# Vectors, x and mem as columns in DRAM, weight transfers issued first, the memory norm applied behind the projections

## What was changed

The host lays the small vectors out as the columns of one 128x256 array, and x and mem as columns of 128x2048, so that the kernel loads them where it uses them and turns nothing with TensorE. SyncE issues the vectors, mem, the first chunk of weights, x and then the rest without waiting; `START` begins with a chunk of `w_mem_kv_2`. The memory is split as `mem * gain`, without its norm; the reciprocal root multiplies the keys and values as they are copied out of PSUM. The norm of x by its own root is taken ahead of the modulation. The relative bias is made by one matmul for eight heads instead of eight, and written to DRAM by a broadcast from eight partitions; the second reading of x (for the residual) lands as columns.

```diff
--- before.py
+++ after.py
@@ -110,7 +110,7 @@
 
 ADA_FIRST, ADA = 4, 12
 IN_A = {}
-START = "aakaakkk"
+START = "kaakakak"
 CHUNKS_A = [("w_ada" if _x == "a" else "w_mem_kv_2", 512 * START[:_i].count(_x), 512, 8) for _i, _x in enumerate(START)]
 for _c in range(10):
     IN_A[_c] = len(CHUNKS_A)
...
@@ -447,15 +449,14 @@
                                  a[name][0, :, c0:c0 + cols].rearrange("(k p) c -> p k c", p=P)).then_inc(done, 16)
 
 
-            sp.dma_start(memN, a["mem_2"][0].rearrange("(t p) f -> p t f", p=P)).then_inc(mem_in, 16)
-            sp.dma_start(xN, a["x"][0].rearrange("(t p) f -> p t f", p=P)).then_inc(x_in, 16)
-
-            sp.wait_ge(cst_in, 48)
-            sp.wait_ge(rows_in, 16 * (len(VEC) + len(VEC2)))
+            sp.dma_start(vec[:, :], a["vectors"]).then_inc(vec_in, 16)
+            sp.dma_start(memT, a["mem_columns"].rearrange("p (k t) -> p k t", t=T)).then_inc(mem_in, 16)
             for n, spec in enumerate(CHUNKS_A):
                 if SLOT_A[n] >= RING:
                     sp.wait_ge(used_a, SLOT_A[n] - RING + 1)
                 load(ring[:, SLOT_A[n] % RING, :], spec, load_a[SLOT_A[n] % RING])
+                if n == 0:
+                    sp.dma_start(xT, a["x_columns"].rearrange("p (k t) -> p k t", t=T)).then_inc(x_in, 16)
 
 
             def moe1_chunk(c, experts, done):
...
@@ -534,17 +535,17 @@
         @block.gpsimd
         def _(pool):
 
-            pool.dma_start(cst[:, :], a["cst"]).then_inc(cst_in, 16)
-            pool.dma_start(rbias[:, :], a["router_bias"][0:1, :].to_broadcast([P, E1])).then_inc(cst_in, 16)
-            pool.dma_start(onehot[0:32, :], a["buckets"]).then_inc(cst_in, 16)
-            pool.wait_ge(bias_staged, 2 * HEADS)
-            pool.dma_start(bias_dram.rearrange("h p c -> p h c"), bias_st).then_inc(bias_out, 16)
+            pool.dma_start(onehot[0:32, :], a["buckets"]).then_inc(tables_in, 16)
+            pool.dma_start(rbias[:, :], a["router_bias"][0:1, :].to_broadcast([P, E1])).then_inc(tables_in, 16)
+            pool.wait_ge(bias_staged, 2)
+            pool.dma_start(bias_dram, bias_st.unsqueeze(1).to_broadcast([HEADS, P, PAD])).then_inc(bias_out, 16)
             pool.wait_ge(bias_out, 16)
+            evacuated(pool, "memkv3_1")
 
             skew = bass.AP(bias_dram.tensor, P - 1, [[PAD - 1, P], [P * PAD, HEADS], [1, T]])
             pool.dma_start(biasT, skew).then_inc(bias_in, 16)
-            evacuated(pool, "av7")
-            pool.dma_start(xN, a["x"][0].rearrange("(t p) f -> p t f", p=P)).then_inc(again_in, 16)
+            evacuated(pool, "in9_1")
+            pool.dma_start(xT, a["x_columns"].rearrange("p (k t) -> p k t", t=T)).then_inc(again_in, 16)
             pool.wait_ge(at_exp, HEADS)
             pool.dma_start(wr1, a["w_router"][0].rearrange("(k p) e -> p k e", p=P)).then_inc(wr1_in, 16)
             evacuated(pool, "route1")
...
@@ -594,26 +595,21 @@
                     act.wait_ge(normed, 2 * n + half + 1)
                     x_high_part(name, half)
 
-            act.wait_ge(rows_zeroed, 1)
-            for table, half in ((VEC, 0), (VEC2, 1)):
-                for name, (r0, n) in table.items():
-                    src = a[name]
-                    if name == "rel_bias":
-                        act.dma_start(vec_rows[r0:r0 + n, half, 0:32], src).then_inc(rows_in, 16)
-                        continue
-                    if name == "conv_w_2":
-                        src = src[0].rearrange("w (k c) -> (w k) c", c=P)
-                    elif len(src.shape) == 1:
-                        src = src.rearrange("(k c) -> k c", c=P)
-                    else:
-                        src = src[0].rearrange("(k c) -> k c", c=P)
-                    act.dma_start(vec_rows[r0:r0 + n, half, :], src).then_inc(rows_in, 16)
-
-            evacuated(act, "vec")
+            act.dma_start(cst[:, :], a["cst"]).then_inc(cst_in, 16)
+            act.wait_ge(vec_in, 16)
             A(csil, vcols("c"), ACT.Silu).then_inc(csil_ready, 1)
-            for dst, nm in ((memT, "memT"), (xT, "xT")):
-                for j in range(4):
-                    copy_out(f"{nm}{j}", dst[:, 2 * j:2 * j + 2, :], full(act, f"{nm}{j}").rearrange("p (k t) -> p k t", t=T))
+            act.wait_ge(mem_in, 16)
+            for k in range(KT):
+                ins = A(PARTS["mem"][0][:, k, :], memT[:, k, :], ACT.Copy, scale=vcol("norm_memkv_g_2", k))
+                if k % 2:
+                    ins.then_inc(x_high, 1)
+            high(0)
+            act.wait_ge(x_in, 16)
+            for j in range(4):
+                A(sq[1][:, 2 * j:2 * j + 2, :], xT[:, 2 * j:2 * j + 2, :], ACT.Square).then_inc(x_squared, 1)
+            copy_out("rel", bias_st[:, 0:T], full(act, "rel")[0:HEADS, 0:T])
+            evacuated(act, "rel")
+            act.sem_inc(bias_staged, 1)
 
             def rms_act(n):
                 act.wait_ge(mean_ready, n + 1)
...
@@ -622,36 +618,33 @@
                 A(rstd_of(n), rstd_of(n), ACT.Exp, scale=-0.5).then_inc(rstd_ready, 1)
 
             rms_act(0)
-            rms_act(1)
 
             def ada_copy(n):
                 if n >= 2:
                     act.wait_ge(mod_full, n - 1)
                 copy_out(f"ada{n}", ada_rows[n % 2])
 
-            for i, x in enumerate(START):
-                g = START[:i].count(x)
-                if x == "a":
-                    ada_copy(g)
-                    continue
-                if g == 0:
-                    normed_high("mem", 0)
-                    high(0)
-                high(g + 1)
-                for j in range(2):
-                    nm = f"memkv{g}_{j}"
-                    if g < 2:
-                        copy_out(nm, memK[:, 4 * g + 2 * j:4 * g + 2 * j + 2, :], full(act, nm).rearrange("p (k t) -> p k t", t=T))
-                    else:
-                        copy_out(nm, memV[:, j, 512 * (g - 2):512 * (g - 1)])
-                if g == 0:
-                    act.wait_ge(bias_staged, HEADS)
-                for h in (2 * g, 2 * g + 1):
-                    ps = full(act, f"rel{h}")
-                    frees(A(bias_st[:, h, 0:T], ps[:, 0:T], ACT.Copy), f"rel{h}")
-                    evacuated(act, f"rel{h}")
-                    act.sem_inc(bias_staged, 1)
+            def mem_values(g, j):
+
+                nm = f"memkv{g}_{j}"
+                if g == 2 and j == 0:
+                    act.wait_ge(mem_rstd_ready, 1)
+                frees(A(memV[:, j, 512 * (g - 2):512 * (g - 1)], full(act, nm), ACT.Copy, scale=mem_rstd[:, j:j + 1]), nm)
+
+            ada_copy(0)
+            ada_copy(1)
+            high(1)
+            high(2)
+            rms_act(1)
+            ada_copy(2)
+            high(3)
+            mem_values(2, 0)
+            high(4)
+            mem_values(2, 1)
+            ada_copy(3)
+            mem_values(3, 0)
             normed_high("h1", 1)
+            mem_values(3, 1)
             for c in range(6):
                 high(5 + c)
                 for j in range(2):
...
@@ -711,8 +704,6 @@
                 if half == 0:
                     high(16)
                 x_high_part("merged", half)
-            for j in range(4):
-                copy_out(f"again{j}", xT[:, 2 * j:2 * j + 2, :], full(act, f"again{j}").rearrange("p (k t) -> p k t", t=T))
             high(17)
             rms_act(2)
             for k in range(KT):
...
@@ -930,20 +921,13 @@
                     dve.wait_ge(x_high, 4 * PART_AT[name] + q // 2 + 1)
                     V.tensor_tensor(lo[:, k, :], WHOLE_X[name][:, k, :], hi[:, k, :].bitcast(F32), ALU.subtract).then_inc(x_low, 1)
 
-            V.memset(vec_rows, 0.0).then_inc(rows_zeroed, 1)
-            ps = full(dve, "vec")
-            frees(V.tensor_copy(vec[:, :], ps[:, 0:256]), "vec")
-            evacuated(dve, "vec")
+            dve.wait_ge(vec_in, 16)
+            dve.wait_ge(cst_in, 16)
+            V.memset(bias_st[:, T:PAD], NEG).then_inc(bias_staged, 1)
             dve.wait_ge(csil_ready, 1)
-            dve.wait_ge(cst_in, 48)
             for k in range(KT):
                 ins = V.tensor_scalar(cs32[:, k, :], ones[:, 0:32], csil[:, k:k + 1], None, ALU.mult)
             ins.then_inc(cs32_ready, 1)
-            for h in range(HEADS):
-                ins = V.tensor_scalar(relb[0:32, h, :], ones[0:32, :], vcol("rel_bias", h)[0:32, :], None, ALU.mult)
-            ins.then_inc(relb_ready, 1)
-            for h in range(HEADS):
-                V.memset(bias_st[:, h, T:PAD], NEG).then_inc(bias_staged, 1)
 
             g_sq, g_both = small[:, 32:40], small[:, 40:48]
             step(V.tensor_tensor(g_both, vcols("final_g"), vcols("norm_mix_g_2"), ALU.mult))
...
@@ -966,34 +950,53 @@
                 evacuated(dve, name)
                 dve.sem_inc(mean_ready, 1)
 
-            def scaled(n, dst, src, gain, shift=None):
+            def scaled(n, dst, src, gain):
                 dve.wait_ge(rstd_ready, n + 1)
                 for k in range(KT):
```

(192 more changed lines are left out.)

## What the kernel has to compute

```python
mod = jax.nn.silu(c) @ w_ada[l] + b_ada[l]                 # 1024 -> 6144
shift1, scale1, gate1, shift2, scale2, gate2 = jnp.split(mod, N_MOD, axis=-1)
h = modulate(rms_norm(x, norm1_g[l]), shift1, scale1)
proj = h @ w_in[l]                                         # 1024 -> 5120
...                                                        # attention, MoE of 64 experts
# second layer
m = rmsnorm(mem, norm_memkv_g)                             # 256 x 1024
kv = (m @ w_kv).reshape(b, ml, 2, MEM_HEADS, MEM_HEAD_DIM) # 1024 -> 2048, keys then values
k, v = kv[:, :, 0], kv[:, :, 1]
...                                                        # convolution, MLA, memory attention, MoE of 16 experts
```

## The kernel as it stood

| | |
|---|---|
| time, median of 3 runs | 1822.7 us (1820.4 to 1822.73) |
| profiled execution, span | 1824.4 us |
| TensorE matmuls busy | 1535.6 us (84%) |
| VectorE, ScalarE busy | 608.8 us (33%), 473.7 us (26%) |
| HBM read, mean rate | 533.40 MB, 294 GB/s |
| chain that ended last | PE 68%, DMA 14%, DMA queue of SyncE 9%, DVE 4% |

### Its profile

The page is one execution under the profiler, slowest core; times in us unless marked ns, Lnnn a source line. Parts: engine busy times, 40 slices in busy tenths (PEclk is TensorE's granted clock), DMA queues, the critical chain, the costliest instruction groups (busy, mean ns, idle before and its releaser), DMA issues.

```text
span 1824.4 us, 24698 instructions
## 1 busy us (share of the span) xinstructions
PE 1535.6 (84%) x9696; PEld 985.5 (54%) x9696; DVE 608.8 (33%) x1351; ACT 473.7 (26%) x733; POOL 6.8 (0%) x13
## 2 busy tenths in 40 slices
PE   5999999889999999999969899988775656666566
PEld 4878888755555555555549788888721211211112
DVE  4523666533332323333362574564320100100001
ACT  4434786201111111111143434534210000000001
POOL 0000000000000000000000000000000000000000
PEclk8999999989999999999989899999888987878877
DMA  9588524559999999999924244353459999999994
GB/s 328 189 309 287 203 95 161 225 204 403 390 404 388 403 390 405 403 391 403 375 81 150 93 139 139 139 186 139 185 220 415 417 422 412 421 420 413 422 415 187
DMA packets 124808, 536.91 MB, mean 294 GB/s; under 512 B 9680, under 2 KB 12939, under 8 KB 82123
## 3 DMA queue, kind: packets, MB, share of 16 engines
q1 hardware_dynamic: 123184, 531.14, 73.6%
q0 software_dynamic: 1248, 4.82, 0.8%
q10 hardware_dynamic: 314, 0.09, 0.0%
HBM read 533.40 MB, written 2.62 MB: 294 GB/s over the span
## 4 chain that ended last, share of the span: by engine, by line
PE 68%; DMA 14%; SPq 9%; DVE 4%; issue 2%; ACT 2%; ACTq 0%; DVEq 0%; PEldq 0%
PE psum L1591 22%; PE psum L1917 13%; DMA ring<-in_w_exp_up_dram 10%; SPq L509 9%; PE psum L1950 7%; PE psum L1889 4%; PE psum L1880 4%; DMA ring<-in_w_exp_down_dram 3%; PE psum L1598 2%; PE psum L2205 2%; PE psum L1673 1%; PE psum L1930 1%; PE psum L1618 1%; PE psum L1607 1%; DVE ring_r L924 1%
## 5 line engine op out<-in xcount | busy, mean ns | idle before, releaser
L1591 PE MATMUL psum<-arena_r,ring_r 128*128 128x256 f32 x3360 | 420.5, 287 | 39.4 <-DVE arena_r L931 28.8
L1591 PEld LDWEIGHTS psum<-arena_r,ring_r 128*128 128x128 f32 x3360 | 411.1, 194 | 50.2 <-issue 36.4
L1917 PE MATMUL psum<-ring,arena 128*64 128x512 f32 x1088 | 241.0, 595 | 0.2 <-DVE arena L1272 0.2
L2205 PE MATMUL psum<-ring,arena 128*32 128x512 f32 x1024 | 159.5, 760 | 96.2 <-DMA ring<-in_w_exp_up_dram 93.6
L924 DVE TENSOR_TENSOR ring_r<-ring,ring_r 128x1024 fp32r<-128x1024 f32 x156 | 181.8, 1221 | 129.9 <-ACT ring_r L584 128.7
L584 ACT ACTIVATE ring_r<-ring 128x1024 fp32r<-128x1024 f32 x156 | 153.4, 1049 | 70.3 <-DMA ring<-in_w_in_dram 38.0
L1917 PEld LDWEIGHTS psum<-ring,arena 128*64 128x64 f32 x1088 | 75.0, 137 | 136.8 <-issue 136.0
L2223 PE MATMUL psum<-ring,arena 128*32 128x512 f32 x512 | 89.4, 834 | 66.2 <-DMA ring<-in_w_exp_down_dram 63.1
L2205 PEld LDWEIGHTS psum<-ring,arena 128*32 128x32 f32 x1024 | 32.2, 125 | 208.1 <-DMA ring<-in_w_exp_up_dram 145.6
L1950 PE MATMUL psum<-ring,arena 128*64 128x512 f32 x544 | 124.2, 598 | 0.0
L1536 DVE TENSOR_TENSOR arena<-arena,psum 128x256 f32<-128x256 f32 x16 | 6.7, 421 | 271.9 <-ACT arena L882 271.9
(11 more groups left out here) (350 smaller groups left out, 1342.7 us busy)
## 6 DMA issues: line engine op xcount, KB each, us to landing
ring<-in_w_gate_e_dram SPq DMA_DIRECT2D x68, 1024.0 KB, 7.9
ring<-in_w_up_e_dram SPq DMA_DIRECT2D x68, 1024.0 KB, 9.9
ring<-in_w_down_e_dram SPq DMA_DIRECT2D x68, 1024.0 KB, 8.6
ring<-in_w_exp_gate_dram SPq DMA_DIRECT2D x64, 1024.0 KB, 23.6
ring<-in_w_exp_up_dram SPq DMA_DIRECT2D x64, 1024.0 KB, 25.5
ring<-in_w_exp_down_dram SPq DMA_DIRECT2D x128, 512.0 KB, 15.3
ring<-in_w_in_dram SPq DMA_DIRECT2D x20, 2048.0 KB, 7.9
ring<-in_w_ada_dram SPq DMA_DIRECT2D x12, 2048.0 KB, 12.3
```

The source lines that it names most:

```text
L1591: ins = product(lambda a_, b_, k, first, last: mm(ps[:, t * T:(t + 1) * T], a_[:, k, c], b_[:, k, :], start=first, stop=last), w, x)
L1917: ins = mm(psum[64 * e:64 * e + 64, 5, :], xg1[:, k, P * j + 64 * e:P * j + 64 * e + 64], ws[e][:, :, k, :], start=(k == 0), stop=(k == KT ...
L2205: ins = mm(psum[32 * q:32 * q + 32, b, :], xg[:, kk, CAP2 * e:CAP2 * (e + 1)], w[:, q // 2, k, (q % 2) * 512:(q % 2 + 1) * 512], start=(kk ...
```

## Forecast, written ahead of the run

TensorE was taken to bound the changed stretch: a start near 20 us, 64 us of work, a 6 us bubble and 1 to 2 us of hand-overs put w_in near 91.5, a 9 us gain, giving 1814 us, range 1807 to 1819.

## Timing with the edit

New time over old: 1.0078, so slower.

The changed kernel takes 1837.5 us (median of 4 runs, 1835.78 to 1839.12) against 1822.7 us before: a ratio of 1.0078, with a 95% interval of 1.0064 to 1.0092. It is slower by 14.8 us. The prediction was 1814 us, with a range of 1807 to 1819.

A forecast was written before the change was run, and what follows sets the result against it.

The forecast's parts named there:

- the likeliest case: Whole kernel: w_in starts 9 us earlier and the kernel takes 1814 us; faster by over 0.2% with chance 0.88.
- The first projection of the memory starts near 20 us: Kernel start: the first projection waits only for mem and 2 MB of weights, starting 18 us earlier than 38.11.
- The three VectorE terms: Before the first projection: four squares 2.5 us, low part of the memory some 3, low part of the weights 4.6.
- the 8 us: Kernel start: the estimated time at which the constants land, before VectorE begins its work.
- A bubble of 6 us: Before the second memory chunk: ScalarE takes its high part after both modulation copies, VectorE's low part follows; 6 us.
- 64 us of work: First projection to w_in: four projections, four modulation chunks with columns, second mean square; 14 + 34 + 12 + 4.
- 1 to 2 us of hand-overs: Between the first projection and w_in: small hand-overs add 1 to 2 us to the chain.
- w_in starts near 91.5: First chunk of w_in: it starts near 91.5 us instead of 100.45, a gain of 9 us.
- The strongest way to the other side: First weight transfers: bias write makes every memory chunk 5 us late; four bubbles less 9 us, 1834 us; slower, chance 0.04.
- What w_in gains reaches the end: From w_in to the end: later work keeps its order, so the 9 us gained at w_in reach the end.
- The second turning of x: Ahead of w_out: removing it gains nothing, since the w_out chunk that follows waits 8.0 us for its transfer.

## Afterwards

### Why the prediction was wrong

The main cause: the write of the relative-bias rows to DRAM reads eight neighbouring SBUF partitions 128 times each and takes 36.2 us, where the write of the kernel before, from 128 partitions, took 12.1. While it is under way, the 2 MB of weights for the second projection of the memory arrive late: 47.5 us after their request, against 21.9 with the write left out. So TensorE stands idle for 27 us early in the kernel. With the eight rows put on partitions twelve apart, and nothing else in the write changed, the write took 17.0 us and the kernel 1817.29 us instead of 1837.47, faster than the 1823.06 of the kernel before (ratio 0.9974, 0.9963 to 0.9986).

The step that failed: the likeliest case gave the bias write no term at all, neither its own length nor what it does to the transfers beside it, though its source had shrunk from 128 partitions to eight neighbours.

Point by point:

- *The first projection of the memory starts near 20 us instead of 38.11, from the constants landing near 8 us and the squares, the low part of the memory and that of the weights behind them.* It started at 20.36. The three VectorE terms held (2.50, 3.25 and 4.63 us). The constants landed by 4.5 us, however; it was the memory that VectorE waited for until 8.04, and later, for 1.9 us, the high part of the weights, which had landed at 14.5. So the 8 us are right by luck.
- *A bubble of 6 us follows, since ScalarE takes the high part of the second memory chunk only after the copies of two modulation chunks.* With the bias write left out this is what happens: the chunk lands near 34.5 us, ScalarE takes it at 38.08 right behind the second copy, and TensorE's idle time is 5.1 us. In the changed kernel ScalarE waits for the chunk itself, until 60.10, and the idle time is 27.2 us. This is where the missing term shows.
- *With 64 us of work, the bubble and 1 to 2 us of hand-overs, w_in starts near 91.5.* It started at 91.46 with the write left out, and at 114.34 in the changed kernel. That 91.46 comes so close is partly luck: the second projection took 13.2 us and not 11.4, as its first 48 matmuls, at a mean granted clock of 0.75, took 7.56 us where the next 48, at 1.00, took 5.61; the first projection, 12.9 us and not 14.0, and the shorter bubble made up for it. The sum leaves out the eight small matmuls that the change replaces, without saying so, and rightly: with them and the old write put back, w_in started at 95.00.
- *The strongest way to the other side: the write falls among the first weight transfers, each memory chunk comes 5 us late, 1834 us.* The right transfer was named, with the wrong shape and size. TensorE's idle time grew by 22 us ahead of one chunk; the next chunk landed late too (36.7 us after its request instead of 12.9), but hid behind work. That 1834 lies near the measured 1837.5 is chance. The write was also blamed for its moment alone, and the moment is not what costs: the same 1532 KB at the same moment from 128 partitions left 1814.36 us.
- *What w_in gains reaches the end.* Without the write w_in starts 9.0 us earlier than before and the kernel ends 7.4 us earlier (1823.06 - 1815.69); its interval, 0.9948 to 0.9973, allows 4.9 to 9.5 us. In the changed kernel w_in starts 13.9 us later and the runs end 14.8 us later.
- *The second turning of x, taken out ahead of w_out, gains nothing.* The wait for the w_out transfer that hid it was 7.97 us before and is 7.71 after.

So the rest of the change is a gain. With only the bias part put back as it was, eight small matmuls and a write from 128 partitions behind the last memory chunk, the kernel takes 1819.57 us (ratio 0.9981, 0.9971 to 0.9990).

Four things stay open. No run shows the write by itself with no other transfer in flight. Only one other placing of eight rows was tried, so the runs do not show how the write's time goes with the distance between the rows. Why eight spread rows still take 17.0 us against 12.3 from 128 partitions is not shown. And that the write and the weights meet on the same DMA engines is argued, from the busy share of 0.50 at 67 GB/s with both still under way; no row here names the engines of a transfer.

### What to carry to other kernels

When a change makes a transfer's source smaller by repeating a few rows, look at which partitions the rows lie on: it can cost more than the bytes tell. A transfer that nobody waits for still counts, if transfers that somebody does wait for are under way beside it; look for it in the landing time of the transfers issued around it. Price each transfer that a change moves or reshapes with its own row before calling the rest a gain.

### What the runs showed of the hardware

The landing time of one write of 1532 KB to DRAM, among weight transfers, was 36.2 us from partitions 0 to 7, 17.0 us from eight partitions twelve apart, and 12.3 us from all 128. The Trainium skill, SBUF — State Buffer, section "Door 1: The DMA port swizzle", places the first on two of 16 ports and the second, by its table, on eight. The order of the three times agrees; their ratio does not go by the number of ports. The Trainium skill, DMA: Bandwidth & Descriptors, section "Rules for kernel authors", says that an outermost dimension under 16 keeps a transfer on at most that many engines. The share in the stretch from 52 to 56 us of the changed kernel (0.50 at 67 GB/s) agrees with eight engines. But the spread rows have the same outermost dimension of eight and landed in 17.0 us, so that limit alone does not make the 36.2.

The granted clock tells on the wait too. In the changed kernel TensorE had been idle since 38.7 us; the clock of the stretch from 52 to 56 us is 0.50, the 1.2 GHz level. The first 48 matmuls after the wait took 8.43 us, at a mean granted clock of 0.66, where the next 48 took 5.61 at 1.00. After the 5 us of idle time in the kernel without the write the first 48 still took 7.56 us, at a mean of 0.75.
